# Eleven of 31 convolution taps summed on VectorE, shifted copies issued by SyncE

## The edit

TensorE's stack now has 5 groups of 4 shifts, 20 taps. The other 11 are summed on VectorE, from the gated tile, by one multiplication and ten fused multiply-adds, each waiting for the one before; four of them come before the eviction of tile m-2 and seven behind it. As `glu` has its channels in another order than the result, one matmul with a permutation (`to_natural`) adds that sum into the tap bank. The four copies of a tile are issued by SyncE, in the queue of the weight chunks. The `glu` tiles lose their padding columns.

```diff
@@ -36,9 +36,10 @@
 
 QUARTER = 32
 SHIFTS = 4
-GROUPS = 8
+GROUPS = 5
+OWN_TAPS = TAPS - GROUPS * SHIFTS
 STK = W + SHIFTS * (GROUPS - 1)
-UW = STK + SHIFTS - 1
+UW = WU
 
 CHUNK = 2048
 PAIR = 2 * P
@@ -327,12 +333,12 @@
         def stacked(m):
             return stack_landed[m % STACK_RING], 16 * SHIFTS * (m // STACK_RING + 1)
 
-        def shifted_copies(eng, m, shifts):
+        def shifted_copies(eng, m):
 
             eng.wait_ge(u_done, m + 1)
             if m >= STACK_RING:
                 eng.wait_ge(pe_conv, m - STACK_RING + 1)
-            for s in shifts:
+            for s in range(SHIFTS):
                 eng.dma_start(STACK[m % STACK_RING][s * QUARTER:(s + 1) * QUARTER],
                               U[m % U_RING][:, s:s + STK]).then_inc(stack_landed[m % STACK_RING], 16)
 
@@ -376,6 +383,7 @@
                 chunk(c)
             c = FIRST_CHUNKS
             for m in range(KT):
+                shifted_copies(sp, m)
                 sp.wait_ge(*stacked(m))
                 for _ in range(BEHIND_STACK[m]):
                     chunk(c)
@@ -439,10 +447,12 @@
                     pe.wait_ge(conv_out if m - 2 < LN_FIRST else yc_done, m - 1)
                 for g in range(GROUPS):
                     for q in range(SHIFTS):
-                        mm = pe.matmul(PS[4 + m % 2][q * QUARTER:(q + 1) * QUARTER, 0:W], DG[m % STACK_RING][:, g, q, :],
-                                       STACK[m % STACK_RING][:, q, SHIFTS * g:SHIFTS * g + W], start=g == 0,
-                                       stop=g == GROUPS - 1, tile_position=(0, q * QUARTER))
-                mm.then_inc(pe_conv, 1)
+                        pe.matmul(PS[4 + m % 2][q * QUARTER:(q + 1) * QUARTER, 0:W], DG[m % STACK_RING][:, g, q, :],
+                                  STACK[m % STACK_RING][:, q, SHIFTS * g:SHIFTS * g + W], start=g == 0,
+                                  stop=False, tile_position=(0, q * QUARTER))
+                pe.wait_ge(tap_sum, m + 1)
+                pe.matmul(PS[4 + m % 2][:, 0:W], TO_NATURAL[:], TS[m % U_RING][:], start=False,
+                          stop=True).then_inc(pe_conv, 1)
 
             for m in range(KT):
                 c = C_IN + m
@@ -692,7 +702,6 @@
 
             for m in range(KT):
                 gate(m)
-                shifted_copies(act, m, range(SHIFTS))
                 if m == LN_FIRST + LAG:
                     act.wait_ge(mean_mm, 1)
                     act.activation(MU[:], PS[6][:, 0:W], ACT.Copy, scale=1.0 / (LN_FIRST * P)).then_inc(mean_done, 1)
@@ -899,14 +906,37 @@
                 dve.scalar_tensor_tensor(out=Y[:, m, :], in0=PS[4 + m % 2][:, 0:W], scalar=par("dw_b", m),
                                          in1=MU[:], op0=ALU.add, op1=ALU.subtract).then_inc(yc_done, 1)
 
+            def own_taps(m, first, last):
+                u, total = U[m % U_RING], TS[m % U_RING]
+                if first == 0:
+                    dve.wait_ge(taps_landed, 32)
+                    dve.wait_ge(u_done, m + 1)
+                    if m >= U_RING:
+                        dve.wait_ge(pe_conv, m - U_RING + 1)
+                for n in range(first, last):
+                    at = GROUPS * SHIFTS + n
+                    column = N_DIAG + m * OWN_TAPS + n
+                    tap = DW[:, column:column + 1]
+                    if n == 0:
+                        step(dve, dve.tensor_scalar(total[:], u[:, at:at + W], tap, None, ALU.mult))
+                        continue
+                    ins = dve.scalar_tensor_tensor(out=total[:], in0=u[:, at:at + W], scalar=tap, in1=total[:],
+                                                   op0=ALU.mult, op1=ALU.add)
+                    if n < OWN_TAPS - 1:
+                        step(dve, ins)
+                    else:
+                        ins.then_inc(tap_sum, 1)
+
             for m in range(KT):
                 gated(m)
+                own_taps(m, 0, OWN_FIRST)
                 if m == 1:
                     dve.wait_ge(bias_mm, 1)
                     dve.tensor_copy(RVT[:, WINDOW + 1:2 * WINDOW + 1],
                                     PS[6][0:HEADS, 0:WINDOW]).then_inc(rows_done, 1)
                 if m >= LAG:
                     conv_tile(m - LAG)
+                own_taps(m, OWN_FIRST, OWN_TAPS)
             conv_tile(KT - 2)
             conv_tile(KT - 1)
             dve.wait_ge(rest_done, 1)
@@ -1199,8 +1229,11 @@
              rows(a["b_o"][0]), rows(a["mlp_norm_g"]), sinks, np.full((1, P), EPS), np.full((1, P), HD * EPS)]
 
 
-    dw = np.concatenate([a["conv_dw"][0], np.zeros((GROUPS * SHIFTS - TAPS, D), np.float32)])
-    dw = dw.reshape(GROUPS, SHIFTS, KT, SHIFTS, QUARTER).transpose(1, 4, 2, 0, 3).reshape(P, N_DW)
+    dw = a["conv_dw"][0]
+    stacked_taps = dw[:GROUPS * SHIFTS].reshape(GROUPS, SHIFTS, KT, SHIFTS, QUARTER)
+    own_taps = dw[GROUPS * SHIFTS:].reshape(OWN_TAPS, KT, P)[:, :, order_in_tile]
+    dw = np.concatenate([stacked_taps.transpose(1, 4, 2, 0, 3).reshape(P, N_DIAG),
+                         own_taps.transpose(2, 1, 0).reshape(P, KT * OWN_TAPS)], axis=1)
 
     head = np.arange(P) // HD
     token = np.arange(P) % OWN
```

More of the change, by code:

```diff
@@ L69 @@
 N_PAR = _at
-N_DW = KT * GROUPS * SHIFTS
+N_DIAG = KT * GROUPS * SHIFTS
+N_DW = N_DIAG + KT * OWN_TAPS
 N_CONST = 4 * P + QUARTER + WU
@@ L75 @@
 STACK_RING = 3
+OWN_FIRST = 4
 LN_FIRST = 4
@@ L131, with build @@
 N_PLACES = RAW_RING + 2 * SPLIT_RING + EXTRA
-def build(nc, w_all, x_t, params, dw_rows, consts, b_q_rows, key_mask, onehot, rel_bias, scratch, out):
+def build(nc, w_all, x_t, params, dw_rows, to_natural, consts, b_q_rows, key_mask, onehot, rel_bias, scratch, out):
     with ExitStack() as ctx:
@@ L177, in build @@
         CON = sb("consts", [P, N_CONST])
-        DW = sb("tap_columns", [P, N_DW])
+        DW = sb("tap_columns", [P, 2 * WIDE // 4 - QUARTER - WU])
         after_taps = base[0]
@@ L208, in build @@
         VS = sb("value_scaled", [P, WU])
+        TS = [sb(f"tap_sum{s}", [P, W]) for s in range(U_RING)]
+        TO_NATURAL = sb("to_natural", [P, P])
         MU = sb("ln_first_mean", [P, W])
@@ L274, in build @@
                                                              sem("gate_done"), sem("gate_masked"))
+        tap_sum = sem("tap_sum")
         u_done, diag_done, pe_conv = sem("u_done"), sem("diag_done"), sem("pe_conv")
@@ L370, in _ @@
             chunk(1)
-            sp.dma_start(DW[:], dw_rows).then_inc(taps_landed, 16)
+            sp.dma_start(DW[:, 0:N_DW], dw_rows).then_inc(taps_landed, 16)
+            sp.dma_start(TO_NATURAL[:], to_natural).then_inc(taps_landed, 16)
             sp.dma_start(CON[:, 4 * P:N_CONST], consts[:, 4 * P:N_CONST]).then_inc(consts_landed, 16)
@@ L850, in _ @@
             dve.memset(ONES, 1.0).then_inc(ones_ready, 1)
-            for s in range(U_RING):
-                dve.memset(U[s][:, WU:UW], 0.0)
             step(dve, dve.memset(RVT[:], NEG))
@@ L1078, in _ @@
             pool.wait_ge(consts_landed, 16)
-            pool.wait_ge(taps_landed, 16)
+            pool.wait_ge(taps_landed, 32)
             pool.wait_ge(ac_done, KT)
@@ L1220 @@
         "dw_rows": np.ascontiguousarray(dw.astype(np.float32)),
+        "to_natural": (order_in_tile[:, None] == np.arange(P)[None, :]).astype(np.float32),
         "b_q_rows": np.ascontiguousarray(np.repeat(a["b_qkv"][0][:D].reshape(2, D // 2), OWN, axis=0)),
@@ L1237 @@
     nc = bacc.Bacc("TRN2", target_bir_lowering=False, num_devices=CORES, dynamic_dma_scratch_size=2048)
-    order = ("w_all", "x_t", "params", "dw_rows", "consts", "b_q_rows", "key_mask", "onehot", "rel_bias")
+    order = ("w_all", "x_t", "params", "dw_rows", "to_natural", "consts", "b_q_rows", "key_mask", "onehot", "rel_bias")
     args = [nc.dram_tensor(f"in_{n}", in_maps[0][n].shape, mybir.dt.from_np(in_maps[0][n].dtype),
```

## The computation

```python
def conformer_conv(x, norm_g, w_in, b_in, dw, dw_b, ln_g, ln_b, w_out, b_out):
    h = rms_norm(x, norm_g)
    u = h @ w_in + b_in
    a, gate = jnp.split(u, 2, axis=-1)
    u = a * jax.nn.sigmoid(gate)
    u = lax.conv_general_dilated(          # depthwise, causal, 31 taps
        u, dw[:, None, :].astype(u.dtype), window_strides=(1,),
        padding=[(CONV_WIDTH - 1, 0)],
        dimension_numbers=("NWC", "WIO", "NWC"),
        feature_group_count=D_MODEL) + dw_b
    u = jax.nn.silu(layer_norm(u, ln_g, ln_b))
    return u @ w_out + b_out

def reference(x, ...):                     # 512 tokens, D_MODEL 1024, float32
    for i in range(DEPTH):                 # DEPTH 2
        j = i // N_MIXERS
        if i % N_MIXERS == 0:
            x = x + conformer_conv(x, ...)
        else:
            x = x + swa_sink_attention(x, ...)
        x = x + sq_relu_mlp(x, mlp_norm_g[i], w_up[i], w_down[i])
    return x
```

## The kernel as it stood

| | |
|---|---|
| time, median of two runs | 379.64 us (362.46 and 396.83) |
| the profiled execution's own time | 362.66 us |
| its span, slowest core | 360.9 us (the cores: 358.5 to 360.9) |
| busy: PE, DVE, ACT, POOL | 342.5, 164.4, 131.0, 82.0 us |
| chain that ended last, by engine | PE 82%, DVE 7%, DMA 4%, ACT 3% |
| tap matmuls (L442), 512 records | 22.3 us busy |
| input projection (L397), 222 columns | 22.8 us and 18.7 us in two groups of 96 |
| diagonals on GpSimd (L1071), 8 | 15.3 us busy, 1911 ns each |
| copies into the stack, 32 DMAs of 110 KB | 4.0 us to landing, median |
| PE busy from 49 to 85 us | 36.00 of 36 us |
| DVE, ACT, POOL busy in the same stretch | 6.53, 5.05, 14.32 us |

### Its profile

One profiled execution on the slowest core, in us unless ns is written; L12 is line 12 of the kernel. 1 busy time (PEld: TensorE's weight loads), 2 busy tenths in 40 slices (PEclk: granted clock), 3 DMA queues, 4 the chain that ended last, 5 costly groups with the idle time before them and its releaser, 6 DMA issues.

```text
span 360.9 us, 5889 instructions; the slowest of 8 cores (358.5 to 360.9 us)
## 1 busy us (share of the span) xinstructions
PE 342.5 (95%) x2428; PEld 280.1 (78%) x2428; DVE 164.4 (46%) x274; ACT 131.0 (36%) x222; POOL 82.0 (23%) x91
## 2 busy tenths in 40 slices
PE   3799999999999999999999999999998889999995
PEld 2698988887998999999999999999963633333331
DVE  1352311123566799889695756575227700101000
ACT  2121000015654666665675364634123611311000
POOL 0045333336200487434442400000020000000000
PEclk9999999999999999999999999999999999999999
DMA  6954888626997799999999658585999999999981
GB/s 115 324 188 121 189 268 255 177 76 181 294 341 263 264 303 325 339 331 333 265 340 339 230 185 272 218 249 202 288 330 344 337 334 345 337 335 344 338 297 31
DMA packets 20091, 96.06 MB, mean 266 GB/s; under 512 B 2352, under 2 KB 8416, under 8 KB 9312
## 3 DMA queue, kind: packets, MB, share of 16 engines
q1 hardware_dynamic: 13936, 90.85, 76.5%
q10 hardware_dynamic: 6096, 4.81, 5.9%
q0 software_dynamic: 32, 0.02, 0.0%
HBM read 91.78 MB, written 0.29 MB: 255 GB/s over the span
## 4 chain that ended last, share of the span: by engine, by line
PE 82%; DVE 7%; DMA 4%; ACT 3%; ACTq 2%; issue 1%; POOL 0%; SPq 0%; DVEq 0%
PE bank L419 27%; PE bank L430 18%; PE bank L397 14%; PE bank L421 12%; PE bank L442 5%; DMA w_raw_in_hi<-in_w_all 3%; DMA stack<-glu 2%; ACTq L336 2%; DVE w_lo L845 1%; ACT w_hi L672 1%; PE bank L592 1%; DVE glu L886 1%; PE bank L636 1%; DVE probs L1028 1%; PE bank L610 1%
## 5 line engine op out<-in xcount | busy, mean ns | idle before, releaser
L845 DVE TENSOR_TENSOR w_lo<-w_raw,w_hi 128x1024 fp32r<-128x1024 f32 x64 | 79.5, 1268 | 24.5 <-ACT w_hi L672 24.5
L419 PE MATMUL bank<-operand,w_hi 128*128 128x384 f32 x256 | 73.9, 363 | 0.7 <-DVE operand L930 0.7
L419 PE MATMUL bank<-hidden,w_hi 128*128 128x384 f32 x256 | 73.5, 360 | 0.0
L672 ACT ACTIVATE w_hi<-w_raw 128x2048 fp32r<-128x2048 f32 x32 | 61.0, 1910 | 16.7 <-PE bank L421 16.7
L421 PE MATMUL bank<-hidden,w_lo 128*128 128x192 f32 x256 | 64.3, 251 | 0.0
L421 PE MATMUL bank<-operand,w_lo 128*128 128x192 f32 x256 | 63.9, 250 | 0.0
L421 PEld LDWEIGHTS bank<-hidden,w_lo 128*128 128x128 f32 x256 | 49.0, 191 | 0.0
L421 PEld LDWEIGHTS bank<-operand,w_lo 128*128 128x128 f32 x256 | 48.8, 190 | 0.0
L419 PEld LDWEIGHTS bank<-operand,w_hi 128*128 128x128 f32 x256 | 48.0, 187 | 0.9 <-DVE operand L930 0.9
L419 PEld LDWEIGHTS bank<-hidden,w_hi 128*128 128x128 f32 x256 | 48.1, 188 | 0.0
L1120 POOL TENSOR_TENSOR hidden<-relu_squared,hidden 128x192 fp32r<-128x192 f32 x32 | 33.1, 1042 | 60.0 <-ACT hidden L727 60.0
(11 more groups left out here) (181 smaller groups left out, 370.8 us busy)
## 6 DMA issues: line engine op xcount, KB each, us to landing
w_raw<-in_w_all SPq DMA_DIRECT2D x65, 1024.0 KB, 12.2
w_raw_in_lo<-in_w_all SPq DMA_DIRECT2D x9, 1024.0 KB, 16.2
w_raw_in_hi<-in_w_all SPq DMA_DIRECT2D x8, 1024.0 KB, 14.4
stack<-glu ACTq DMA_DIRECT2D x32, 110.0 KB, 4.0
w_raw_in_residual<-in_w_all SPq DMA_DIRECT2D x2, 1024.0 KB, 23.7
w_raw_in_hi<-in_w_all SPq DMA_DIRECT2D x4, 256.0 KB, 9.3
residual<-in_x_t SPq DMA_DIRECT2D x4, 222.0 KB, 7.7
squares<-bias_scratch ACTq DMA_DIRECT2D x2, 384.0 KB, 13.1
```

The source lines that it names most:

```text
L419: pe.matmul(bank[:, 0:2 * W], wh[:, kk, js], operand.rearrange("p h t -> p (h t)"), start=start, stop=False)
L672: act.activation(hi_of(c)[:], raw(c)[:], ACT.Copy).then_inc(w_hi_done, 1)
L845: ins = dve.tensor_tensor(out=lo_of(c)[:, cols], in0=raw(c)[:, cols], in1=hi_of(c)[:, cols].bitcast(F32), op=ALU.subtract)
```

## Expected

TensorE was taken to pace the convolution stage; 3.5 us saved ahead of the last input projection plus 0.4 us at the end gave 3.9 us, less perhaps 0.7 us for collisions: 359.4 us, range 356.5 to 363.5 us.

## On the chip

The kernel now needs 2.5% more time.

The change made the kernel slower. The ratio to the kernel before is 1.0252, with a 95% interval of 1.0224 to 1.0281; the medians of the compared runs are 371.64 us and 362.54 us. Times and ratios here compare the runs that the chip's slower state did not disturb (the medians of all runs are 386.09 and 382.72 us); of the last experiment there is no such run, and only its trace up to the output projection is used.

What follows compares the result with a forecast made beforehand.

Steps and rivals of the forecast that it cites:

- TensorE's side: Convolution stage: 12 of 32 narrow matmuls go, one permutation matmul comes; taps 2.04 us, tile 8.25 us instead of 8.95.
- the forecast's own figure: Whole kernel: 3.9 us saved, less perhaps 0.7 us for collisions, so 3.2 us off 362.6 us.
- The price of one tap: VectorE in the convolution stage: each of 11 dependent operations on 192 columns takes 0.46 us, 5.1 us a tile.
- VectorE's tile at 6.7 us, with 1.5 us to spare: Convolution stage: VectorE's taps, two scalings, gated product and eviction sum to 6.7 us, inside TensorE's 8.25 us tile.
- such a case (2.08 us): VectorE's gated product: one that ran beside GpSimd's diagonals took 2.08 us instead of 0.45.
- 0.7 us for the whole kernel: Convolution stage: collisions of VectorE with GpSimd take perhaps 0.7 us off the 3.9 us saving.
- The end: After the last input projection: VectorE needs 6.5 us, then 0.3 us sum and 2.04 us taps; 8.9 us against 9.25.
- the forecast had it 3.5 us earlier: Last input projection: taps of tiles 0 to 4 ahead of it save 5 x 0.70 = 3.5 us.
- The copies in SyncE's queue: Shifted copies may queue behind a 1 MB chunk, but each has nearly two tiles of lead, except the first and last.
- Later stages only shift: Stages after the convolution: they are TensorE's and should only shift.
- The way to the other side: VectorE collides with GpSimd about 1.6 us twice a tile; its 9.9 us tile becomes the pace, near 368 us; slower chance 0.06.

Runs made afterwards that it cites:

- the last experiment: From tile 3 GpSimd builds only the first of 20 diagonal blocks, against the changed kernel with copies on ScalarE; stage 78.6 against 82.2 us.

## Review

### Why the prediction was wrong

The forecast was 359.4 us, 0.9% less; the kernel became 2.5% slower, from 362.5 to 371.6 us. The main cause is VectorE. With the 11 taps its tile takes 8.5 us, not 6.7, in a chain from 20.9 us to the eviction of tile 6 at 89.75 us, and TensorE waits for its evictions before the layer norm. With the copies issued by ScalarE, leaving out ten of the eleven operations cut the stage (from VectorE's first gate scaling to the output projection) from 82.2 to 66.2 us, and the kernel took 359.1 us, against 362.3 us before on that chip.

- **TensorE's side was right.** It was to save 0.70 us a tile, with 20 narrow matmuls and a permutation at 2.04 us, a tile 8.25 us. From 47.67 to 55.97 us, from one tile's taps to the next, are 8.30 us, against 8.95 us before. The input projection of tile 6 ended at 64.34 us instead of 67.24: 2.9 us ahead. All of that was then lost at the first wait. With ten of VectorE's operations left out and the copies on ScalarE, which leaves TensorE's side as it is, the gain came to 362.3 - 359.1 = 3.2 us, the forecast's own figure.
- **The price of one tap was right.** 0.46 us was estimated; the mean is 465 ns, 5.0 us a tile.
- **The step that failed: VectorE's tile at 6.7 us, with 1.5 us to spare.** It is 8.5 us (turns of 8.0 to 8.5 us, and one of 10.1). The sum took busy times and no waits. Before, the gate half was scaled about 3 us before the value half was ready, and the sigmoid on ScalarE and the mask on GpSimd went by in that gap:

```profile
64.27 0.39 DVE L874 TENSOR_TENSOR gate_scaled<-bank,rstd 128x222 f32<-128x222 f32 x1 [2.76 <-PE bank L397]
67.28 0.39 DVE L879 TENSOR_TENSOR value_scaled<-bank,rstd 128x222 f32<-128x222 f32 x1 [2.62 <-PE bank L397]
67.76 0.45 DVE L886 SCALAR_TENSOR_TENSOR glu<-value_scaled,params,gate_masked 128x222 f32<-128x222 f32 x1
```

Now VectorE is late, both halves lie ready, it scales them back to back and stands 0.99 us for the mask, each tile. Right behind the mask GpSimd starts the next diagonals, and VectorE's product beside them takes 1.43 us instead of 0.45, in five of the eight tiles; in tiles 1 and 6 taps run beside them instead. Together 2.0 us, less some overlap. The prediction had seen such a case (2.08 us) but took 0.7 us for the whole kernel. With the diagonals cut down to one block the product took 0.45 us and the tile 7.52 us. The Trainium skill, "SBUF — State Buffer", section "Who interferes with whom", says that a VectorE instruction with two SBUF inputs contends with a GpSimd instruction that reads SBUF; these rows agree: the product starts 0.07 us after the diagonals and ends 0.24 us after them.
- **The lag from the first tile was left out.** The taps of tile 0 stand ahead of tile 1's gating in VectorE's order: it began at 28.86 us, 24.63 before. At 8.5 us a tile against TensorE's 8.3 us, this is never made up. The two gate scalings, before and then after:

```profile
24.63 0.38 DVE L874 TENSOR_TENSOR gate_scaled<-bank,rstd 128x222 f32<-128x222 f32 x1
```

```profile
28.86 0.38 DVE L881 TENSOR_TENSOR gate_scaled<-bank,rstd 128x222 f32<-128x222 f32 x1
```

- **The wait for the first mean was not seen.** TensorE stood 4.47 us for the mean of tiles 0 to 3. It came from the lag, though, and was for the most part no loss by itself: with these evictions put ahead of the gating the wait went on the slowest core, the one in the last sums grew from 4.7 to 6.0 us, and only 1.4 us of the stage were won. Behind this wait came the turn of 10.1 us, in which VectorE stood 1.68 us for the subtraction of this mean; the prediction has no term for it.
- **The end was mis-sized.** VectorE was to evict tile 6 about 6.5 us after the last input projection. That ended at 79.99 us, the eviction began at 89.75 us: 9.8 us. Behind it TensorE ran at half clock (3.29 us for the taps instead of 1.83). From the end of the last input projection to the end of the last taps passed 15.0 us, where the forecast had 8.9 and the kernel before took 9.25. That is 5.7 us of the loss; the other 3.5 us are that this projection itself ended at 79.99 us instead of 76.51, where the forecast had it 3.5 us earlier.
- **The clock.** The granted clock was 0.50 (1.2 of 2.4 GHz) from 68 to 72 us and from 88 to 94 us, behind waits of 4.5 us and of 1.8 and 2.9 us. With matmuls whose results nobody reads put into the waits it stayed at 1.00 there, and the stage took 2.9 us less (2.2 us by the medians of the cores). So of the 9.2 us lost a quarter to a third is the clock's, and it too follows from VectorE's lateness. The Trainium skill, "TensorE: Matmul & The Clock Gate", section "What's actually happening", has the two states as well, the lower one for an idle array.
- **The copies in SyncE's queue were called harmless, which held by luck.** They cost nothing here because VectorE was slower still, and not because of the lead of two tiles that the prediction gave them. With VectorE relieved of ten operations SyncE's chain (issue, land behind a 1 MB chunk, issue the chunk) took 8.4 us a turn, TensorE stood 5.6 us for tile 6's copies, and the kernel remained 0.8% slower than before. So a faster VectorE alone did not bring the forecast's gain. Issuing the copies on ScalarE while VectorE kept its taps made the stage 3.1 us longer, not shorter: ScalarE's activation for the mean stood behind them.
- **Later stages only shift: right.** The output projection began 9.2 us later and the span grew by 9.2 us.

The way to the other side that the prediction named (VectorE's tile becomes the pace, 368 us) was the one that came, with a chance of 0.06 for over 2% slower that was too low. Its price was made otherwise, though: it had two collisions of 1.6 us a tile and a tile of 9.9 us, and what came was one wait of 0.99 us and one collision of 0.98 us in a tile of 8.5 us, with the lag and the clock on top.

### What to carry to other kernels

Before work is moved to an engine with much idle time, write down its whole turn in program order, with the waits that its lateness will expose, and not the sum of busy times; a margin of 18% on a chain that crosses three engines was none here. If the new work stands ahead of what other engines wait for, count the lag of the first turn and follow it to the last one. When one engine's chain is relieved and the gain doesn't come, look for a second chain of nearly the same length, such as a queue that waits for a landing in each turn.

### What the runs showed of the hardware

- A VectorE product of two SBUF tiles (222 columns) took 0.45 us alone and 1.43 us when GpSimd's 1.26 us operation on 640 columns had started 0.07 us before it. With that operation cut to 0.24 us it took 0.45 us.
- Copies of 104 KB, four per tile, landed in 3.1 us (median) on SyncE's queue when it followed VectorE's slower pace, and in 6.1 us when VectorE was relieved and each tile's copies were issued right behind a 1 MB chunk.
- Matmuls whose results nobody reads, 0.33 us each, were worth 2.9 us of the stage on the slowest core. With them the granted clock stayed at 1.00 where it had been 0.50 behind waits of 4.5 and 2.9 us.
